# Late chunks of a routed expert layer: one-hots of four tokens at once, the index read from PSUM

### Which function is being tuned?

```python
def peer_mixer(h, w_q, sub_keys, u_tab, v_tab):
    '''PEER: per token, 8 heads retrieve top-16 of PEER_N single-neuron experts via product keys.'''
    ...
        q = (xb @ w_q).astype(f32).reshape(tb, PEER_HEADS, 2, PEER_DHALF)
        s = jnp.einsum('thpd,hpnd->thpn', q, sub_keys.astype(f32))
        s_top, i_top = lax.top_k(s, PEER_TOPK)
        ...
        g = jax.nn.softmax(best, axis=-1)
        act = jax.nn.gelu(jnp.einsum('thkd,td->thk', u_tab[idx], xb).astype(f32))
        wgt = (g * act).astype(xb.dtype)
        return jnp.einsum('thk,thkd->td', wgt, v_tab[idx])
```

### What was edited?

A late chunk handles its four tokens as one group. The indices stay in PSUM (bank `pm[:, 1]`) and VectorE compares them with the iota for both one-hots, where ScalarE made the second by Abs and Relu. ScalarE multiplies the first one-hot by the high part of the weight (a Copy with a scale per token), GpSimd by the low part. The one-hots have buffers of their own outside `w_lo`, so `w_lo` alternates between its two halves; GpSimd makes the low part of every even late chunk in two halves, VectorE that of every odd one. The bank of the index is no longer used to turn `ada` rows, so each `ada` group waits for the one before.

```diff
-GROUPS = SEQ // 2
-LATE = GROUPS // 2
+TOKS = 4
+LATE = SEQ // TOKS
...
+POOL_ALL = POOL_LOWS + LATE // 2
...
-        oh_lo = sb("oh_lo", [P, 2, 2, NKEY], F32R)
-        oh_eq = sb("oh_eq", [P, 2, 2, NKEY], BF16)
+        oh_b = sb("oh_b", [P, TOKS, NKEY], F32R)
+        oh_hi = sb("oh_hi", [P, TOKS, NKEY], F32R)
+        oh_eq = sb("oh_eq", [P, TOKS, NKEY], BF16)
...
-        oh_b = w_lo[:, 0, 0:512].rearrange("p (g t n) -> p g t n", g=2, t=2)
-        oh_hi = w_lo[:, 0, 512:1024].rearrange("p (g t n) -> p g t n", g=2, t=2)
+        oh_lo = hid_split[:, :, SEQ:T].rearrange("p (t a) n -> p t a n", t=TOKS)
...
# GpSimd
-                def firsts(i, first):
-                    for r in range(2):
-                        pool.wait_ge(eq_ready, i * 2 + (g0 + r + 1))
-                        if lay or not first:
-                            pool.wait_ge(oh_used, i * 2 + (g0 + r - 1))
...
-                        pool.tensor_tensor(oh_hi[:, r], oh_eq[:, r], w_h, ALU.mult)
-                        pool.tensor_tensor(oh_lo[:, r], oh_eq[:, r], w_l, ALU.mult).then_inc(oh_ready, 1)
+                def low_part(i, c, slot, part):
+                    half = slice(part * (D // 2), part * (D // 2) + D // 2)
+                    pool.wait_ge(hi_done, i * 4 + (m0 + EARLY + c + 1))
+                    last = pool.tensor_tensor(w_lo[:, c % 2, half], raw[:, slot, half], w_hi[:, c % 2, half].bitcast(F32),
+                                              ALU.subtract)
+                    if part:
+                        last.then_inc(lo_pool, 1)
+
+                def times_low(i, c):
+                    pool.wait_ge(eq_ready, i * 4 + (g0 + c + 1))
+                    if lay or c:
+                        pool.wait_ge(oh_used, i * 4 + (g0 + c))
+                    w_l = sel_w[:, 1, bass.ds(i * 16 + c * TOKS, TOKS)].bitcast(F32)
+                    pool.tensor_tensor(oh_lo, oh_eq[:].rearrange("p t (a n) -> p t a n", a=4),
+                                       w_l.unsqueeze(2).unsqueeze(3).to_broadcast([P, TOKS, 4, 32]),
+                                       ALU.mult).then_inc(oh_lo_ready, 1)
+
+                def late_two(i, c, slot, final=False):
+                    times_low(i, c + 1)
+                    if not final:
+                        low_part(i, c + 2, slot, 0)
+                        times_low(i, c + 2)
+                        low_part(i, c + 2, slot, 1)
...
# ScalarE
-                        for t in range(2):
-                            last = act.activation(oh_b[:, r, t, :], iota, ACT.Abs, scale=-1.0,
-                                                  bias=sel_i[:, 1, bass.ds(i * 16 + (4 * s + 2 * r + t), 1)])
...
-                        act.activation(oh_b[:, r], oh_b[:, r].bitcast(F32), ACT.Relu, bias=1.0,
-                                       scale=-1.0).then_inc(ob_act, 1)
...
+                def times_high(i, c):
+
+                    act.wait_ge(eq_ready, i * 4 + (g0 + c + 1))
+                    if lay or c:
+                        act.wait_ge(oh_used, i * 4 + (g0 + c))
+                    for t in range(TOKS):
+                        last = act.activation(oh_hi[:, t, :], oh_eq[:, t, :], ACT.Copy,
+                                              scale=sel_w[:, 0, bass.ds(i * 16 + (c * TOKS + t), 1)].bitcast(F32))
+                    last.then_inc(oh_hi_ready, 1)
...
+                def u_late(i, c):
+
+                    times_high(i, c + 1)
+                    act.wait_ge(split_used, i * 4 + (m0 + EARLY + c + 1))
...
+                        high((c + 2) % 4, c % 2, i * 16 + (full0 + EARLY * 4 + (c + 2) // 4 * 16))
+                    gelu_in_place(c)
...
# TensorE
-                        if c < EARLY:
-                            pe.wait_ge(mod_ready, g)
+                        pe.wait_ge(mod_ready, g)
...
-                    for r in range(2):
-                        g = i * 8 + (g0 + 2 * s + r)
-                        pe.wait_ge(ob_act, g + 1)
-                        pe.wait_ge(oh_ready, g + 1)
-                        if not (first and s == 0):
-                            pe.wait_ge(w_made, g - 1)
...
-                    pe.wait_ge(lo_done, i * 4 + (l0 + EARLY - POOL_LOWS + s + 1))
-                    u_low(s % 4, 1)
+                    n = i * 4 + (g0 + s)
+                    pe.wait_ge(ob_ready, n + 1)
+                    pe.wait_ge(oh_hi_ready, n + 1)
+                    pe.wait_ge(oh_lo_ready, n + 1)
+                    if not (first and s < 2):
+                        pe.wait_ge(w_made, n - 1)
+                    for t in range(TOKS):
+                        out = pm[:, 2 + s % 2, t * P:t * P + P]
+                        mm(out, oh_b[:, t, :], oh_hi[:, t, :], start=True, stop=False)
+                        last = mm(out.rearrange("p (a n) -> p a n", a=4), oh_b[:, t, :], oh_lo[:, t], start=False, stop=True)
+                    last.then_inc(oh_used, 1)
+                    if s % 2 == 0:
+                        pe.wait_ge(lo_pool, i * 2 + (lay * POOL_ALL + POOL_LOWS + s // 2 + 1))
+                    else:
+                        pe.wait_ge(lo_done, i * 2 + (l0 + EARLY - POOL_LOWS + s // 2 + 1))
+                    u_low(s % 4, s % 2)
...
# VectorE
+                def second_hot(i, c):
+
+                    if lay or c:
+                        dve.wait_ge(oh_used, i * 4 + (g0 + c))
+                    tt_(oh_b[:], numbers, bc(pm[:, 1, bass.ds(i * 16 + (SEQ + c * TOKS), TOKS)], P, TOKS, NKEY),
+                        ALU.is_equal).then_inc(ob_ready, 1)
...
+                def u_late(i, c, slot, first=False, final=0):
+
+                    if final < 2:
+                        second_hot(i, c + 1)
+                    if c % 2 == 0:
+                        low(i * 4 + (m0 + EARLY + c + 1), slot, 1)
+                    dve.wait_ge(oh_used, i * 4 + (g0 + c + 1))
...
+                    times_g(i, c)
+                    if not final:
+                        first_hot(i, c + 2)
+                    dve.wait_ge(w_made, i * 4 + (g0 + c + 1))
+                    dve.wait_ge(u_gelu, i * 4 + (l0 + c + 1))
+                    product(i * 4 + (EARLY + c), c)
```

More of the change, by code:

```diff
@@ L126 @@
     _m += _c if _kind == "split" else 0
-    _l += (_c - POOL_LOWS if _name[:2] == "uv" else _c) if _kind == "split" else 0
+    _l += (_c - POOL_ALL if _name[:2] == "uv" else _c) if _kind == "split" else 0
     _u += 0 if _name[:3] == "ada" else {"uv0": EARLY, "uv1": EARLY, "gla_out": 0, "rg_out": 0}.get(_name, _c)
@@ L400, in build_step, with freed, u_freed, v_freed @@
         GATE_OUTS = [3, 5]
-        def freed(eng, name, c, first_half=False):
-            if first_half:
-                eng.wait_ge(lo_pool, c + (int(name[2]) * POOL_LOWS + 1))
-            else:
-                eng.wait_ge(lo_done, c + (LOWS[name] + 1 - (POOL_LOWS if name[:2] == "uv" else 0)))
+        def freed(eng, name, c):
+            eng.wait_ge(lo_done, c + (LOWS[name] + 1))
+        def u_freed(eng, lay, c):
+            late = (c - EARLY) // 2 + 1
+            if c < POOL_LOWS:
+                eng.wait_ge(lo_pool, lay * POOL_ALL + c + 1)
+            elif c < EARLY:
+                eng.wait_ge(lo_done, LOWS[f"uv{lay}"] + c - POOL_LOWS + 1)
+            elif c % 2 == 0:
+                eng.wait_ge(lo_pool, lay * POOL_ALL + POOL_LOWS + late)
+            else:
+                eng.wait_ge(lo_done, LOWS[f"uv{lay}"] + EARLY - POOL_LOWS + late)
+        def v_freed(eng, lay, c):
+            eng.wait_ge(lo_done, c + (LOWS[f"uv{lay}"] + NKEY - POOL_ALL + 1))
         def mix_src(at):
@@ L450, in _ @@
                         rg_freed(sp_, len(RG_ITEMS) - RING + s)
+                    elif n and order[n - 1][:2] == "uv":
+                        v_freed(sp_, int(order[n - 1][2]), NKEY - RING + s)
                     elif n:
@@ L484, in _ @@
                     else:
-                        with sp_.Fori(1, (POOL_LOWS + RING) // RING) as i:
+                        with sp_.Fori(1, POOL_LOWS // RING + 1) as i:
                             for s in range(RING):
-                                freed(sp_, name, i * RING - RING + s, first_half=True)
+                                sp_.wait_ge(lo_pool, i * RING + (lay * POOL_ALL - RING + s + 1))
                                 sp_.dma_start(raw[:, s, :], u_tab[lay, i * RING + s]).then_inc(raw_full[s], 16)
-                        with sp_.Fori((POOL_LOWS + RING) // RING, NKEY // RING) as i:
+                        for c in range(POOL_LOWS, EARLY):
+                            u_freed(sp_, lay, c)
+                            sp_.dma_start(raw[:, c % RING, :], u_tab[lay, c + RING]).then_inc(raw_full[c % RING], 16)
+                        with sp_.Fori(1, LATE // RING) as i:
                             for s in range(RING):
-                                freed(sp_, name, i * RING - RING + s)
-                                sp_.dma_start(raw[:, s, :], u_tab[lay, i * RING + s]).then_inc(raw_full[s], 16)
+                                if s % 2 == 0:
```

(165 more changed lines are left out.)

56 lines of the change are left out of this document (16 added, 40 removed).

### What does the profiler show before the change?

One profiled execution on the slowest core, in us unless ns is written; L12 is line 12 of the kernel. 1 busy time (PEld: TensorE's weight loads), 2 busy tenths in 40 slices (PEclk: granted clock), 3 DMA queues, 4 the chain that ended last, 5 costly groups with the idle time before them and its releaser, 6 DMA issues.

```text
span 2151.6 us, 42191 instructions
## 1 busy us (share of the span) xinstructions
PE 2079.5 (97%) x14238; PEld 1840.2 (86%) x14238; DVE 1540.4 (72%) x2898; ACT 1385.6 (64%) x2509; POOL 930.3 (43%) x825
## 2 busy tenths in 40 slices
PE   6999899999999999999999889999999999999998
PEld 3778899999999987777778889999999997777776
DVE  3436579727888878878867654994688887877775
ACT  3535444547888876767754644576788886776774
POOL 1010047756888722223302400878488882222330
PEclk9999999999999999999999999999999999999999
DMA  9745447775555578888854443555544447888883
GB/s 353 273 150 182 154 137 244 241 262 200 188 189 188 196 245 300 294 300 301 292 196 131 139 142 125 167 184 179 190 137 136 136 137 260 301 292 301 297 295 118
DMA packets 125493, 459.94 MB, mean 214 GB/s; under 512 B 14016, under 2 KB 14544, under 8 KB 124352
## 3 DMA queue, kind: packets, MB, share of 16 engines
q1 hardware_dynamic: 102976, 377.14, 51.2%
q0 software_dynamic: 21504, 79.53, 10.0%
q10 hardware_dynamic: 896, 1.76, 0.2%
HBM read 449.93 MB, written 8.44 MB: 213 GB/s over the span
## 4 chain that ended last, share of the span: by engine, by line
PE 83%; issue 6%; DVE 4%; POOL 4%; DMA 2%; ACT 1%; POOLq 0%; SPq 0%; DVEq 0%; ACTq 0%
PE pm L1378 11%; PE pm L1380 11%; PE pm L1379 11%; PE pu L1305 10%; PE pu L1310 9%; PE pu L1306 9%; POOL w_lo L553 4%; PE pu L1174 3%; PE pu L1175 3%; PE pu L1176 3%; PE pm L1338 3%; PE pm L1339 3%; PE pm L1196 1%; PE pm L1642 1%; PE pm L1187 1%
## 5 line engine op out<-in xcount | busy, mean ns | idle before, releaser
L1702 DVE TENSOR_TENSOR w_lo<-raw,w_hi 128x1024 fp32r<-128x1024 f32 x508 | 660.3, 1300 | 457.7 <-ACT w_hi L737 374.9
L737 ACT ACTIVATE w_hi<-raw 128x1024 fp32r<-128x1024 f32 x600 | 633.0, 1056 | 403.1 <-PE pm L1380 224.3
L1305 PE MATMUL pu<-hid_hi,w_hi 128*128 128x256 f32 x2048 | 501.6, 285 | 4.3 <-ACT w_hi L737 4.3
L1306 PE MATMUL pu<-hid_lo,w_hi 128*128 128x256 f32 x2048 | 493.2, 279 | 0.0
L1305 PEld LDWEIGHTS pu<-hid_hi,w_hi 128*128 128x128 f32 x2048 | 386.4, 189 | 29.1 <-issue 26.6
L1378 PE MATMUL pm<-w_hi,hid_lo 128*128 128x512 f32 x1024 | 403.9, 394 | 2.3 <-DVE hid_lo L1962 2.3
L1380 PE MATMUL pm<-w_lo,hid_lo 128*128 128x512 f32 x1024 | 402.4, 393 | 0.0
L1379 PE MATMUL pm<-w_hi,hid_lo 128*128 128x512 f32 x1024 | 401.7, 392 | 0.0
L1306 PEld LDWEIGHTS pu<-hid_lo,w_hi 128*128 128x128 f32 x2048 | 386.2, 189 | 0.0
L553 POOL TENSOR_TENSOR w_lo<-raw,w_hi 128x1024 fp32r<-128x1024 f32 x96 | 230.0, 2401 | 199.7 <-ACT w_hi L737 199.5
L1310 PE MATMUL pu<-hid_hi,w_lo 128*128 128x256 f32 x2048 | 292.5, 285 | 2.7 <-POOL w_lo L553 2.2
(11 more groups left out here) (278 smaller groups left out, 3026.3 us busy)
## 6 DMA issues: line engine op xcount, KB each, us to landing
raw<-in_u_tab SPq DMA_DIRECT2D x256, 512.0 KB, 3.5
raw<-in_v_tab SPq DMA_DIRECT2D x256, 512.0 KB, 3.5
raw<-in_ada SPq DMA_DIRECT2D x80, 512.0 KB, 3.6
raw<-in_wq SPq DMA_DIRECT2D x32, 512.0 KB, 3.4
raw<-in_gla_in SPq DMA_DIRECT2D x24, 512.0 KB, 4.2
raw<-in_rg_in SPq DMA_DIRECT2D x20, 512.0 KB, 3.5
arena<-in_ada SPq DMA_DIRECT2D x8, 1024.0 KB, 16.6
arena<-in_gla_state POOLq DMA_DIRECT2D x8, 512.0 KB, 12.6
```

Source lines behind the costliest of these rows:

```text
L737: act.activation(w_hi[:, s2, :], raw[:, s4, :], ACT.Copy).then_inc(hi_done, 1)
L1305: mm(pu[:, s, 0:SEQ], w_hi[:, s % 2, kk * P:kk * P + P], hid_hi[:, kk, 0:SEQ], start=(kk == 0), stop=False)
L1306: mm(pu[:, s, 0:SEQ], w_hi[:, s % 2, kk * P:kk * P + P], hid_lo[:, kk, 0:SEQ], start=False, stop=False)
L1702: tt_(w_lo[:, s2 if l2 is None else l2, :], raw[:, s4, :], w_hi[:, s2, :].bitcast(F32), ALU.subtract).then_inc(lo_done, 1)
```

### How long did it take before?

| what | value |
|---|---|
| time, median of three | 2153.1 us |
| profiled execution: time, span | 2153.42 us, 2151.6 us |
| TensorE busy | 2079.5 us (97%) |
| VectorE, ScalarE, GpSimd busy | 1540.4, 1385.6, 930.3 us |
| L1338 and L1339 TensorE: one-hot matmuls, 8 to a late chunk | 512 of each |
| L737 ScalarE: high part of a chunk (1650 to 1690 us) | 1040 ns |
| L843 ScalarE: gelu in place (same stretch) | 366 ns |
| L875 ScalarE: Relu of two tokens' one-hot (same stretch) | 419 ns |
| L553 GpSimd: low part of an early chunk | 2401 ns |
| L593 GpSimd in that stretch | 0.61 us, or 1.60 us where it starts inside VectorE's L1702 |

### What did the forecast say?

TensorE was taken to bound the late chunks at 3.82 us each, with 3.73 us needed for 32 matmuls. About 0.04 us saved times 128 chunks gave 5 us, so likeliest 2148 us, range 2138 to 2160.

### Faster or slower?

About level: a run takes 0.43% less time than it did.

The kernel takes 2145.42 us after the change (median of five runs, 2143.15 to 2146.11) against 2153.1 us before (five runs, 2151.85 to 2156.25). The medians are 7.7 us apart. The recorded ratio of the runs is 0.9957 with a 95% interval of 0.9946 to 0.9969, which is 9.3 us less (6.7 to 11.6): the gain is clear of noise, its size is known to a few us. The profiled execution has a span of 2144.3 us, against 2151.6 us.

A forecast was written before the change was run, and what follows sets the result against it.

The forecast's parts named there:

- TensorE sets the pace, and nothing else does: Late chunks, second layer: TensorE alone bounds them, busy 59.64 of 60 us; gains of other engines off the path worth nothing.
- The 4.00 us is the loop's turn, and it stays: TensorE's late chunks: of steps 4.00 and 3.73 us, the longer was read as the loop's turn, unchanged by the change.
- At most 0.09 us of a chunk, 0.04 likely, times 128: Late chunks: gain at most 3.82 - 3.73 = 0.09 us each, likely about 0.04, times 128 chunks = 5 us.
- The 3.82 us: Time of a second-layer late chunk on TensorE, from 503 matmuls started in 60 us, 32 to a chunk.
- The origin of the gain: Late chunks: about 5 us would come from one-hot groups that wait for GpSimd's 1.6 us products.
- the other engines fit under TensorE's time of a chunk: Late chunks after the change: GpSimd 2.4 us without collisions, VectorE 3.3, ScalarE 3.0, all under 3.73 us.
- The way to a slower kernel: Every second late chunk: VectorE's 1.47 us low part holds GpSimd's product beyond 2.8 us; 16 us lost, 2164 us.

### Why was the prediction right, and where steps of it were not?

The forecast was 2148 us within 2138 to 2160, faster by 5 us; measured were 2145.4 us and 7.7 us less between medians.

The main cause: in the kernel before, GpSimd's last one-hot product of a late chunk is held by VectorE's low part (1.60 us in place of 0.61), TensorE's second group of one-hots waits for it, and a late chunk of the second layer takes 3.84 us where its matmuls need 3.72. After the change the product starts ahead of the low part and is not held. The number that shows it: with only VectorE's low part cut to 128 of 1024 columns in the old kernel, every late chunk of the second layer takes 3.72 us and the kernel 2144.8 us, beside 2154.5 us for the kernel before on that chip; the whole change brings 2145.4 against 2153.1 us. With one product less on GpSimd and the low part whole, it is 2144.5 us.

Point by point:

- "TensorE sets the pace, and nothing else does" was wrong in the second layer. The pace was a closed round of 3.84 us between GpSimd and VectorE: a GpSimd product holds VectorE's low part, which holds GpSimd's next product, and three more products follow. The held products end every 3.83 to 3.86 us, whatever TensorE's steps (3.70 to 4.05 us); TensorE waits for them in about three chunks of four. It looked saturated (59.64 of 60 us busy) since its matmuls are drawn 0.28 us long: of a step of 0.35 us only 0.08 shows as idle. What shows the waits is the step between starts.
- "The 4.00 us is the loop's turn, and it stays" was wrong. TensorE's loop takes four chunks a turn. With it written out every step became 3.84 us and the time stayed, 2154.9 against 2154.5 us. After the change the loop is still there and every step is 3.72 us. The turn did make one chunk longer, by some 0.16 us over 3.84, but the next two were shorter by as much together, because the round through the other engines had not moved.
- "At most 0.09 us of a chunk, 0.04 likely, times 128" was mis-sized, for it averaged two different stages, and 0.04 was a guess with no row behind it: that the total came near is in part luck. Measured: 0.12 us a chunk in the second layer, 7.8 us over 64 chunks, and 0.03 us a chunk in the first, 1.9 us. The 3.82 us came from a count of matmul records; the chain gives 15.4 us for four chunks, 3.84 each. In the first layer most last products are held just as long, but half of its chunks have 0.54 us of matmuls of the `ada` matrix in front. Those chunks take 4.42 to 4.49 us before and after the change; the others took 3.78 to 3.86 us and take 3.71 to 3.85. That the `ada` matmuls give the held product room is argued, not tried. The two stages give 9.7 us; the 2.4 us that the rest of the profiled pair took back lie almost all ahead of the first late chunk, where kernels with the same code differ by more than that: 499.4 us after the change, but 495.6 us in the same code with the high product put back on GpSimd in the late chunks.
- The origin of the gain was named rightly: one-hot groups of TensorE that wait for GpSimd's 1.6 us products.
- The forecast that the other engines fit under TensorE's time of a chunk held for the kernel after. Measured for a chunk of 3.72 us in the second layer: GpSimd 37.43 / 60 x 3.72 = 2.3 us (forecast 2.4), VectorE 3.05 (3.3), ScalarE 2.5 (3.0; its four copies of 0.39 us overlap and take 1.28 us together).
- The way to a slower kernel, a low part that holds the four-token product beyond 2.8 us, did not come about, because the product starts 0.50 to 0.57 us ahead of the low part. It was near: with the high product put back in front of it on GpSimd, the low product started 0.49 us behind the low part and took 2.02 us, the two products together 3.02 us from start to end, and the kernel took 2186.5 us.

The Trainium skill, page "SBUF — State Buffer", section "Who interferes with whom", says that a VectorE instruction with two SBUF inputs contends with a GpSimd instruction that reads SBUF, and "Issue order, not op shape, decides who blocks." The trace agrees on both: a product started 0.18 to 0.40 us behind the low part takes 1.6 us instead of 0.61, and a product started 0.51 us ahead takes its 1.04 us while the low part takes 1.61 instead of 1.21. The same section says that a VectorE instruction with at most one SBUF input does not contend outside the modes that use two ports; the trace agrees here too, for the compare that reads the index from PSUM runs from 1647.68 to 1648.37 us beside GpSimd's product of 1647.78 us, and both take the 0.69 and 1.04 us that they take in every chunk of that stretch.

### What carries over to other kernels?

Where an engine seems saturated, look at the steps between its starts and compare them with the best step of the same work: 0.12 us in 3.84 was nearly invisible in the busy share (59.64 of 60 us) and was what this change won in the second layer. A GpSimd duration with two values (0.61 and 1.60 us) was a hold by another engine here; where you see one, find out which of the two starts first, and let the one that is waited for start ahead, make the other shorter, or give work to a third engine. To tell which of two rounds sets the pace, look for one whose events keep their distance while the other's vary. Before a long chunk step is charged to a loop's turn, add up the steps of a whole turn: if the others are short by as much, as here, the turn costs nothing and something else sets the sum.

### What did the runs show of the hardware?

- The hold works both ways, and neither engine is shown idle: the duration of the loser grows. VectorE's low part took 1.5 us (1.21 alone) where a GpSimd product was still running at its start and itself held the next product to 1.60 us; cut to 128 columns it took 0.52 us and the product 0.64 on average. The times behind the holder's end are steady: a held low part ends 1.07 to 1.09 us after it, a held product of 256 elements 0.46 to 0.48, one of 512 elements 0.89 to 0.91.
- On GpSimd one product of 512 elements took 1.04 us where two of 256 elements took 1.19 us together. On VectorE the compare of 512 elements with the index in PSUM took 0.69 us where two of 256 from SBUF took 0.83 us together.
- The late chunks of the second layer ran in a row at 3.72 us, with TensorE loading weights for all of 60.00 us: at the full granted clock these 32 matmuls step every 0.11 to 0.12 us, the 128-column ones as slowly as the 256-column ones.
